# Attention scores issued by pairs of heads, alternately into two banks, in an 8-core decoder trunk

### What does this kernel compute?

```python
def mixer_ab(h, w_in, ...):
    proj = h @ w_in
    ...
    for g in range(N_DIL):                      # windows 128, 512, 2048; rates 1, 4, 16
        q = apply_rope(rms_norm(qkv[:, :, 0, g], q_g[g]), pos)
        k = apply_rope(rms_norm(qkv[:, :, 1, g], k_g[g]), pos)
        o, l = dilated_group_attention(q, k, qkv[:, :, 2, g], DIL_RATES[g], DIL_WINDOWS[g] // DIL_RATES[g])
        outs.append(o)
        lses.append(l)
    wts = jax.nn.softmax(jnp.stack(lses), axis=0)
    b_out = jnp.sum(wts[..., None] * jnp.stack(outs), axis=0)
    return jnp.concatenate([a_out, b_out], axis=-1) @ w_out      # then the residual, the FFN, layer 1
```

### What does the change do?

TensorE's order becomes one by pairs of heads. `pair_scores(p)` issues the score matmuls of heads 2p and 2p+1 alternately, and waits until VectorE has read both banks of the pair before. The order in a pair is: both wide-row steps (pairs 0 and 1), the scores of the next pair, the two transposes, the two value products of the pair before. ScalarE takes the two exponentials of a pair one after the other, with a probability copy before and one after them, and then the split of a chunk. VectorE splits its share of that chunk directly after the second head of the pair; before, it did so one head later (`LO_LATER = 1`).

```diff
-        SPLIT_AFTER_HEAD = {0: C_OUT + 2, 2: C_OUT + 3, 4: C_OUT + 4}
+        SPLIT_AFTER_PAIR = {0: C_OUT + 2, 1: C_OUT + 3, 2: C_OUT + 4}
-        LO_LATER = 1
...
-            for hd in range(HEADS):
+            def exponent(hd):
                 act.wait_ge(softmax_in, hd + 1)
                 act.activation(sm[:, hd % 2, :], sm[:, hd % 2, :], ACT.Exp, bias=nmax[:, hd:hd + 1], scale=-1.0,
                                accum_out=den[:, hd:hd + 1]).then_inc(exp_done, 1)
-                if hd >= 1:
-                    prob_copy(hd - 1)
-                if hd in SPLIT_AFTER_HEAD:
-                    split_hi(SPLIT_AFTER_HEAD[hd])
+
+            for p in range(PAIRS):
+                if p >= 1:
+                    prob_copy(2 * p - 2)
+                exponent(2 * p)
+                exponent(2 * p + 1)
+                if p >= 1:
+                    prob_copy(2 * p - 1)
+                if p in SPLIT_AFTER_PAIR:
+                    split_hi(SPLIT_AFTER_PAIR[p])
+            prob_copy(HEADS - 2)
             prob_copy(HEADS - 1)
...
-            def scores(hd):
-                p, r0 = hd // 2, HEAD * (hd % 2)
-                hr = slice(r0, r0 + HEAD)
-                bank = SCORE[hd % 2]
-                if hd >= 2:
-                    pe.wait_ge(softmax_in, hd - 1)
-                pe.matmul(ps[:, bank, 0:N0], qT[hr, 0, p, :], kT0[hr, p, :], start=True, stop=True)
+            def pair_scores(p):
+
+                heads = [(SCORE[e], slice(HEAD * e, HEAD * e + HEAD)) for e in range(2)]
+                if p >= 1:
+                    pe.wait_ge(softmax_in, 2 * p)
+                for bank, hr in heads:
+                    pe.matmul(ps[:, bank, 0:N0], qT[hr, 0, p, :], kT0[hr, p, :], start=True, stop=True)
                 for g, kT in ((1, kT1), (2, kT2)):
                     for r in range(CLASSES):
                         sl = slice(SLOT * r, SLOT * r + SLOT)
-                        ins = pe.matmul(ps[sl, bank, N0 + (g - 1) * P:N0 + g * P], qT[hr, g, p, sl],
-                                        kT[hr, p, r * P:(r + 1) * P], start=True, stop=True)
-                ins.then_inc(scores_done, 1)
+                        for bank, hr in heads:
+                            ins = pe.matmul(ps[sl, bank, N0 + (g - 1) * P:N0 + g * P], qT[hr, g, p, sl],
+                                            kT[hr, p, r * P:(r + 1) * P], start=True, stop=True)
+                            if g == 2 and r == CLASSES - 1:
+                                ins.then_inc(scores_done, 1)
...
-            for hd in range(HEADS):
-                if hd < 4:
-                    c, i = C_OUT + hd // 2, hd % 2
-                    if i == 0:
-                        split_ready(c)
-                    ins = wide_row(c, i, hd, OUT, cat_hi, cat_lo, hd == 0, False)
-                    if i == 1:
-                        ins.then_inc(chunk_done, 1)
-                turn_probs(hd)
-                if hd + 2 < HEADS:
-                    scores(hd + 2)
-                if hd == HEADS - 1:
-                    turn(TR_B, b_nat[:, 0:2 * P], P, (b_ready, 1))
-                if hd >= 1:
-                    weigh(hd - 1)
+            for p in range(PAIRS):
+                if p < 2:
+                    split_ready(C_OUT + p)
+                    wide_row(C_OUT + p, 0, 2 * p, OUT, cat_hi, cat_lo, p == 0, False)
+                    wide_row(C_OUT + p, 1, 2 * p + 1, OUT, cat_hi, cat_lo, False, False).then_inc(chunk_done, 1)
+                if p + 1 < PAIRS:
+                    pair_scores(p + 1)
+                turn_probs(2 * p)
+                turn_probs(2 * p + 1)
+                if p >= 1:
+                    weigh(2 * p - 2)
+                    weigh(2 * p - 1)
+            turn(TR_B, b_nat[:, 0:2 * P], P, (b_ready, 1))
+            weigh(HEADS - 2)
             weigh(HEADS - 1)
...
-                if hd - LO_LATER in SPLIT_AFTER_HEAD:
-                    split_lo(SPLIT_AFTER_HEAD[hd - LO_LATER])
+                if hd % 2 == 1 and hd // 2 in SPLIT_AFTER_PAIR:
+                    split_lo(SPLIT_AFTER_PAIR[hd // 2])
```

More of the change, by code:

```diff
@@ L1050, in _ @@
             pe.wait_ge(tr_used, len(KQ_TILES))
-            scores(0)
-            scores(1)
+            pair_scores(0)
             pe.wait_ge(act_evac, len(ACT_TILES))
             pe.wait_ge(cat_l, 1)
-            for hd in range(HEADS):
-                if hd < 4:
-                    c, i = C_OUT + hd // 2, hd % 2
-                    if i == 0:
-                        split_ready(c)
-                    ins = wide_row(c, i, hd, OUT, cat_hi, cat_lo, hd == 0, False)
-                    if i == 1:
-                        ins.then_inc(chunk_done, 1)
-                turn_probs(hd)
-                if hd + 2 < HEADS:
-                    scores(hd + 2)
-                if hd == HEADS - 1:
-                    turn(TR_B, b_nat[:, 0:2 * P], P, (b_ready, 1))
-                if hd >= 1:
-                    weigh(hd - 1)
+            for p in range(PAIRS):
[12 more added lines that the diff above has]
+            weigh(HEADS - 2)
             weigh(HEADS - 1)
```

### What does the profiler show before the change?

How to read it: one execution, slowest core, us unless ns; L and a number is a source line. 1 busy time by engine, 2 the same in 40 slices (tenths; PEclk the granted TensorE clock), 3 DMA queues, 4 the chain that set the end, 5 groups by cost and what they waited for, 6 DMA issues and landing times.

```text
span 449.9 us, 5599 instructions; the slowest of 8 cores (429.0 to 449.9 us)
## 1 busy us (share of the span) xinstructions
PE 423.9 (94%) x2119; PEld 292.4 (65%) x2119; DVE 266.8 (59%) x437; ACT 194.0 (43%) x196; POOL 245.1 (54%) x162
## 2 busy tenths in 40 slices
PE   5999999997998897999999999999889899999997
PEld 4999976995996666667666666766555463333332
DVE  1674224999958999244699888877895822100000
ACT  3673256126117171756686767766661020010100
POOL 2335156848637777452479999999965900000000
PEclk9799999999899896999999999999998868888888
DMA  7999945622223994499999999999999999988910
GB/s 164 297 283 358 331 176 194 217 87 95 93 95 102 328 350 154 164 310 313 307 306 312 318 337 295 315 330 336 342 335 304 334 343 347 347 299 251 331 74 23
DMA packets 21161, 115.87 MB, mean 258 GB/s; under 512 B 2288, under 2 KB 5200, under 8 KB 8976
## 3 DMA queue, kind: packets, MB, share of 16 engines
q1 hardware_dynamic: 20848, 115.13, 78.3%
q10 hardware_dynamic: 288, 0.39, 0.3%
HBM read 115.25 MB, written 0.26 MB: 257 GB/s over the span
## 4 chain that ended last, share of the span: by engine, by line
PE 74%; DVE 18%; POOL 2%; issue 2%; DMA 2%; ACT 1%; SPq 0%; DVEq 0%; ACTq 0%
PE ps L1125 18%; PE ps L841 17%; PE ps L843 15%; PE ps L842 15%; DVE w_lo L1293 6%; PE ps L857 3%; POOL taps_pool L611 2%; DMA ring<-w_all 2%; PE ps L959 1%; PE ps L963 1%; DVE kn L1308 1%; PE ps L972 1%; DVE st_y L1284 1%; ACT w_hi L640 1%; DVE st_m L1301 1%
## 5 line engine op out<-in xcount | busy, mean ns | idle before, releaser
L553 POOL TENSOR_TENSOR w_lo<-ring,w_hi 128x768 fp32r<-128x768 f32 (+1 forms) x43 | 113.6, 2657 | 56.8 <-ACT w_hi L640 56.3
L1293 DVE TENSOR_TENSOR w_lo<-ring,w_hi 128x1280 fp32r<-128x1280 f32 (+1 forms) x43 | 84.9, 1981 | 39.3 <-ACT w_hi L640 39.2
L841 PE MATMUL ps<-w_hi,xg 128*128 128x512 f32 (+1 forms) x204 | 85.9, 421 | 10.2 <-DVE w_lo L1293 6.8
L640 ACT ACTIVATE w_hi<-ring 128x2048 fp32r<-128x2048 f32 (+1 forms) x43 | 80.6, 1875 | 34.1 <-PE ps L843 33.0
L843 PE MATMUL ps<-w_lo,xg 128*128 128x512 f32 (+1 forms) x204 | 82.7, 406 | 0.0
L842 PE MATMUL ps<-w_hi,xg 128*128 128x512 f32 (+1 forms) x204 | 82.6, 405 | 0.0
L841 PEld LDWEIGHTS ps<-w_hi,xg 128*128 128x128 f32 (+1 forms) x204 | 52.9, 259 | 16.9 <-issue 12.4
L843 PEld LDWEIGHTS ps<-w_lo,xg 128*128 128x128 f32 (+1 forms) x204 | 52.8, 259 | 5.4
L842 PEld LDWEIGHTS ps<-w_hi,xg 128*128 128x128 f32 (+1 forms) x204 | 53.1, 260 | 4.8
L841 PE MATMUL ps<-w_hi,xT_hi 128*96 128x512 f32 (+1 forms) x120 | 47.6, 396 | 4.6 <-DVE w_lo L1293 2.1
L553 POOL TENSOR_TENSOR w_lo<-extra,w_hi 128x768 fp32r<-128x768 f32 x16 | 47.7, 3009 | 2.6 <-ACT w_hi L640 2.6
(11 more groups left out here) (205 smaller groups left out, 620.0 us busy)
## 6 DMA issues: line engine op xcount, KB each, us to landing
ring<-w_all SPq DMA_DIRECT2D x56, 1024.0 KB, 8.1
extra<-w_all SPq DMA_DIRECT2D x31, 1024.0 KB, 8.1
w_raw<-w_all SPq DMA_DIRECT2D x6, 1024.0 KB, 16.2
ring<-w_all SPq DMA_DIRECT2D x6, 768.0 KB, 13.0
xT<-xT_d SPq DMA_DIRECT2D x8, 256.0 KB, 8.8
ring<-w_all SPq DMA_DIRECT2D x8, 256.0 KB, 9.8
xg_raw<-w_all SPq DMA_DIRECT2D x2, 1024.0 KB, 9.7
extra<-w_all SPq DMA_DIRECT2D x2, 768.0 KB, 12.3
```

The costliest lines, as they stand in the source:

```text
L553: pool.tensor_tensor(cut(w_lo), z, cut(w_hi).bitcast(F32), ALU.subtract).then_inc(lo_pool, 1)
L640: act.activation(cut(w_hi), z, ACT.Copy).then_inc(hi_ready, 1)
L841: pe.matmul(o, x_hi, hi, start=first, stop=False)
L1293: v.tensor_tensor(cut(w_lo), z, cut(w_hi).bitcast(F32), ALU.subtract).then_inc(lo_dve, 1)
```

### How long did it take before?

| what | value |
|---|---|
| time, median of 3 executions | 437.71 us (436.82 to 437.99) |
| profiled execution, span of its slowest core, core 7 | 449.9 us |
| spans of the 8 cores in that execution | 429.0 to 449.9 us |
| mean granted TensorE clock, cores 0 to 3, median | 0.975 |
| mean granted TensorE clock, cores 4 to 7, median | 0.927 |
| TensorE (PE) busy | 423.9 us, 94% of the span |
| VectorE (DVE) busy | 266.8 us, 59% |
| ScalarE (ACT) busy | 194.0 us, 43% |
| GpSimd (POOL) busy | 245.1 us, 54% |
| first score matmul to the first matmul of the fifth output-projection row | 186.19 to 213.52 us |

### What did the forecast say?

TensorE bounded attention before; afterwards VectorE–ScalarE turns end at 7.2, 13.4 and 19.7 us, then 2.2, 1.3, 0.5 and 3.9 give 27.6 us against 27.3. With the rest unchanged: 438.0 us, range 435.4 to 440.0.

### What happened to the run time?

The kernel now needs 1.3% more time.

The kernel went from 437.26 us (median of 4 executions, 436.38 to 437.99) to 442.75 us (4 executions, 442.64 to 442.94). The ratio is 1.0127 with a 95% interval of 1.0102 to 1.0152: about 5.5 us slower, outside the range that was given.

What follows compares the result with a forecast made beforehand.

Steps and rivals of the forecast that it cites:

- the two heads of a pair overlap in the array: TensorE's score matmuls: about 1.2 to 1.35 us a pair instead of 2.4, some 4.4 us less work over four pairs.
- a ring through VectorE and ScalarE takes the saving back: Attention: VectorE's next mask step waits for exponentials, a copy and ScalarE's split, leaving almost none of 4.4 us in the time.
- 6.25 us a turn: VectorE and ScalarE, one round of waits: 1.6 + 0.7 + 0.5 + 1.8 + 1.45 and 0.2 for handovers.
- The 0.71 us that I gave an exponential: ScalarE: an exponential occupies 0.71 us by distance between starts, entered as 0.7 in the round of waits.
- TensorE stands still for about 5 us in the last two pairs: TensorE in pairs 2 and 3: idle some 5 us, as much as the overlapping scores saved.
- the stage from the first score to the fifth output row takes 27.6 us against 27.3, and the rest of the kernel is unchanged: Attention, first score to fifth output row: 27.6 us against 27.3; everything else as before, so 438.0 us in all.
- The way to slower: Attention: half arrays don't overlap (1.2 us later), handovers add 0.2 us a turn and at the end; 439.8 us; slower by over 0.3%: 0.35.
- the handovers: Between engines in the round of waits: 0.2 us a turn; in the slower case 0.2 us more a turn and at the end.

### Why was the prediction wrong?

I predicted 438.0 us, within 435.4 to 440.0; it is 442.75 us. The main cause of the slowdown is TensorE's clock. The new order makes TensorE wait three times in the last two pairs of heads, 1.76, 2.23 and 0.76 us on most cores. From the end of the second wait the granted clock was 0.50 for 13.2 us, 1.2 instead of 2.4 GHz, while TensorE worked in all but the third wait. With the waits filled by useless matmuls and nothing else changed, the granted clock stayed at 1.00, and the stretch from the first score to the first feed-forward matmul took 34.27 us instead of 39.24: the clock cost 5.0 us of the 5.1 that the stretch lost. The kernel so filled took 1.0015 times the time before (0.9977 to 1.0052), the changed one 1.0127.

The Trainium skill, page "TensorE: Matmul & The Clock Gate", Part 1, says that a gate lets TensorE run at half or at full clock, by how busy TensorE has been. The traces of this stretch agree on the two levels: 1.00 on every core before, and 0.50 in the long part from the second wait on after. They also show the clock fall behind waits of 2.2 us and less.

Step by step:

- That the two heads of a pair overlap in the array: right. A pair's scores occupy 1.23 us instead of 2.40, at the short end of the 1.2 to 1.35 us named, and 4.7 us are saved where I said 4.4. The page "TensorEngine Tiling (Array Packing)" of the Trainium skill, Key Properties, says that tiles of the array work independently; the trace agrees, with 32 instructions in 0.60 us where one head's 16 took 0.57.
- That a ring through VectorE and ScalarE takes the saving back (VectorE's mask steps wait for its share of a weight split, which waits for ScalarE's two exponentials, a copy and its own share): right, and nearly rightly sized. I said 6.25 us a turn, with turns that end 7.2, 13.4 and 19.7 us after the first score. On core 6 they ended at 7.2, 13.4 and 19.5 us (197.09, 203.27 and 209.44 less 189.90). The 0.71 us that I gave an exponential is its row's length and not a distance between starts as I wrote, but by distance the second one of a pair takes 0.72 us, so nothing in the sum moves. With VectorE's split moved one pair later alone, the stretch became 3.6 us shorter; with the waits filled and the clock at 1.00 both times, the same move took off 3.0 us (34.27 to 31.30).
- That TensorE stands still for about 5 us in the last two pairs: right, 4.75 us (1.76 + 2.23 + 0.76).
- That the stage from the first score to the fifth output row takes 27.6 us against 27.3, and the rest of the kernel is unchanged: this step failed. At full clock it holds: with the waits filled the stage took 27.47 us. In the changed kernel it took 30.7 to 31.0 us, and the rest was not unchanged, for the output rows and the turn to the feed-forward behind it took 7.7 to 9.1 us instead of 6.8. I priced every matmul behind a wait with a duration read at the granted clock of 1.00. The stage before had no stop, so its rows could not show another level there.
- The way to slower that I named (no overlap in the half arrays, slower handovers, 439.8 us) isn't the one that happened. The overlap came, and the handovers took no more than I gave them: a turn took 6.17 us.

What is not settled: why three cores had two falls of the clock and five had one, with the same instructions and the same first wait of about 1.75 us. The five took 39.16 to 39.31 us for the stretch, the three 38.63, 38.63 and 40.13. The cores differed before they reached it: on the three the clock had also been at 0.50 from some 4.7 us before the first score, on the five from some 16.5 us before. Nor do the runs say how much waiting TensorE stands before its clock falls. They show that 0.56 + 1.57 us, with a transpose between, was too much, and that a single wait of 1.75 us was followed by half clock on three cores and not on the other five.

### What carries over to other kernels?

Where TensorE is busy without a gap, its time isn't spare: a change that trades matmul time for as much waiting is not neutral, since the matmuls behind the waits may run at half clock, and here they did for some 13 us in a stretch with 4.75 us of waiting. Before work on an engine is moved, write down the ring that it closes (who waits for whom, once round) and look for what is left of the waits; here a wait of VectorE for ScalarE, placed one pair later, where the data is ready, took 3.6 us out of the stretch, and 3.0 us where the clock was 1.00 both times. To tell whether a loss behind a wait is the clock, fill the wait with matmuls that nobody reads and look at the same stretch again.

### What did the runs show of the hardware that I had not expected?

- Half clock far outlasts the stop that brings it. With VectorE's split one pair later TensorE waited 0.56 + 1.57 us, then ran 10.2 us without a gap at 0.50 before 1.00 was granted again, and that cost 4.4 us (a stretch of 35.67 us, against 31.30 with the two waits filled).
- It can fall twice. On core 0 of the changed kernel the granted clock was 0.50 for some 3 us, 1.00 again, and then 0.50 for 13 us.
- Useless matmuls in waits made the stretch 5.0 us shorter (39.24 to 34.27 us). They lay in the shadow of the waits: the stage from the first score to the fifth output row came out at 27.46 or 27.47 us on all 8 cores of the first such run.
